# A table load ahead of the gelu, scores that wait for their own keys, and a last stage in four tiles

## The diff under test

Three things change. (1) The tiny exponential that loads ScalarE's table at the head of a step becomes a function that takes the table's function, and a gelu of one column of a constant is put behind the exponentials of each step that has a gelu; it writes a second column of `spare`. (2) The scores of query block n wait for the transposed keys and copied values number n + 1 of their pass, in place of the last ones; the small block waits for the last ones itself. (3) In layer 1 the last down projections, the final norm and the output go over four tiles of 343, 343, 214 and 128 columns.

```diff
-             (1, 1): pairs(LAYER[1]["cut"]), (2, 0): pairs(LAYER[1]["fcut"])}
+             (1, 1): pairs(LAYER[1]["cut"]), (2, 0): pairs([384, 727, 1070, 1284, 1412])}
...
     def beside_act(nm, k, ready, step):
         n, j = divmod(k, 4)
-        if k < 12:
+        nt = len(TILES[nm])
+        if n < nt:
             norm_act_square(nm, n, j, ready)
         if n and j == 0:
             norm_act_root(nm, n - 1)
-        if n == 3:
+        if n == nt:
             for c4 in range(4):
-                step(2, c4)
+                step(n - 1, c4)
...
             if qs[n] == "small":
                 q = nxt()
                 at_bank["s", p, n, 0] = q
+                pe.wait_ge(*at("k_T", (l, p, len(kvs) - 1)))
+                pe.wait_ge(*at("v_copy", (l, p, len(kvs) - 1)))
                 pe.wait_ge(*at("cache_in", (l, p)))
...
-            if n == 0:
-                pe.wait_ge(*at("k_T", (l, p, len(kvs) - 1)))
-                pe.wait_ge(*at("v_copy", (l, p, len(kvs) - 1)))
+            pe.wait_ge(*at("k_T", (l, p, n + 1)))
+            pe.wait_ge(*at("v_copy", (l, p, n + 1)))
...
-        def act_exp_table():
-
-            act.activation(out=spare[:, :], in_=eps[:, 0:1], func=AF.Exp)
+        def act_table(func):
+
+            k = 0 if func == AF.Exp else 1
+            act.activation(out=spare[:, k:k + 1], in_=eps[:, 0:1], func=func)
...
                 if inside(t - 3):
-                    act_exp_table()
+                    act_table(AF.Exp)
                 if inside(t - 2):
                     act_qT(*pn(t - 2))
                 if inside(t - 3):
                     act_exp(*pn(t - 3))
+                    if gv_at(t) or u_at(t):
+                        act_table(AF.Gelu_apprx_tanh)
                 if gv_at(t):
                     act_gelu(*gv_at(t))
...
+        last = TILES[nm_next] if l else tiles
+        nl = len(last)
+
         def pe_last(m, ti):
 
-            a, z = tiles[ti]
+            a, z = last[ti]
...
-            for k in range(12):
+            for k in range(4 * nl):
                 for m in range(4 * (k % 4), 4 * (k % 4) + 4):
                     pe_last(m, k // 4)
                 beside_pe(nm_next, k)
-            beside_pe(nm_next, 12)
+            beside_pe(nm_next, 4 * nl)
...
         def final_dve(n, c4):
-            a, z = tiles[n]
+            a, z = last[n]
             if c4 == 0:
                 dve.wait_ge(*at("nrm_rs", (nm_next, n)))
-            if n == 2 and c4 in AT_ONCE:
+            if n == nl - 1 and c4 in AT_ONCE:
...
-                for n, (a, z) in enumerate(tiles):
+                for n, (a, z) in enumerate(last):
                     for c4 in range(4):
-                        sp.wait_ge(*(at("fin_z", c4) if n == 2 and c4 in AT_ONCE else at("fin_y", (n, c4))))
+                        sp.wait_ge(*(at("fin_z", c4) if n == nl - 1 and c4 in AT_ONCE else at("fin_y", (n, c4))))
                         sp.dma_start(out=y_o[:, 4 * c4:4 * c4 + 4, a - f0:z - f0],
                                      in_=xT[:, 4 * c4:4 * c4 + 4, xc(a):xc(z)]).then_inc(*up("y_out", (n, c4), 16))
```

More of the change, by code:

```diff
@@ L470, in beside_dve @@
         n, j = divmod(k, 4)
-        if n == 3:
-            norm_dve_root(nm, 2)
+        if n == len(TILES[nm]):
+            norm_dve_root(nm, n - 1)
             for c4 in range(4):
-                step(2, c4)
+                step(n - 1, c4)
         elif n and j:
@@ L730, in attention @@
         qT = mem("qT", [128, 4, 128], BF16)
-        spare = mem("spare", [128, 1])
+        spare = mem("spare", [128, 2])
         kf, ks_, vf, vs_ = [mem("st_" + c, [128, 128]) for c in ("kf", "ks", "vf", "vs")]
@@ L1666, in pe_last @@
                 if m == 0 and g == 10:
-                    pe.wait_ge(*at("glu", (l, NFF - 1, ti)))
+                    pe.wait_ge(*at("glu", (l, NFF - 1, [f for f, (x, y) in enumerate(tiles) if x <= a < y][0])))
                 v = slab(s, 4)
@@ L1671, in pe_last @@
                                     gT[g % 2][:, k, fw(a):fw(z)], start=(g == 9 and k == 0), stop=(g == 10 and k == 3))
-                if m % 8 == 7 and ti == 2:
+                if m % 8 == 7 and ti == nl - 1:
                     done(s, "down_mm", (l, 10, m, ti))
@@ L1760, in act_side @@
                 act_silu(*part[-1])
-            for k in range(13):
-                ready = [("x_s2", (l, "dn", 10, k - 8))] if k >= 8 else [("down_add", (l, 10, 4 * (k % 4) + 3, k // 4))]
+            for k in range(4 * nl + 1):
+                end = 4 * nl - 4
+                ready = [("x_s2", (l, "dn", 10, k - end))] if k >= end else [("down_add", (l, 10, 4 * (k % 4) + 3, k // 4))]
                 beside_act(nm_next, k, ready, final_act if nm_next[0] == 2 else
@@ L1767, in dve_add @@
         def dve_add(g, m, ti):
-            dve_into_x(l, 80, m, at_bank["dn", g, m, ti], *tiles[ti], ("down_mm", (l, g, m, ti)),
+            dve_into_x(l, 80, m, at_bank["dn", g, m, ti], *(last if g == 10 else tiles)[ti], ("down_mm", (l, g, m, ti)),
                        ("down_add", (l, g, m, ti)))
@@ L1833, in dve_side @@
                 dve_gain(1, 0)
-            for k in range(13):
+            for k in range(4 * nl + 1):
                 ti, j = divmod(k, 4)
-                for m in range(4 * j, 4 * j + 4) if k < 12 else []:
+                for m in range(4 * j, 4 * j + 4) if ti < nl else []:
                     dve_add(10, m, ti)
-                if ti == 2:
-                    dve_samples(l, 80, ("down_add", (l, 10, 4 * j + 3, 2)), (l, "dn", 10, j), 4 * j, 4 * j + 4)
+                if ti == nl - 1:
+                    dve_samples(l, 80, ("down_add", (l, 10, 4 * j + 3, ti)), (l, "dn", 10, j), 4 * j, 4 * j + 4)
                 beside_dve(nm_next, k, final_dve if nm_next[0] == 2 else
@@ L1890, in sp_side @@
             if l == 1:
-                for n, (a, z) in enumerate(tiles):
+                for n, (a, z) in enumerate(last):
                     for c4 in range(4):
-                        sp.wait_ge(*(at("fin_z", c4) if n == 2 and c4 in AT_ONCE else at("fin_y", (n, c4))))
+                        sp.wait_ge(*(at("fin_z", c4) if n == nl - 1 and c4 in AT_ONCE else at("fin_y", (n, c4))))
                         sp.dma_start(out=y_o[:, 4 * c4:4 * c4 + 4, a - f0:z - f0],
                                      in_=xT[:, 4 * c4:4 * c4 + 4, xc(a):xc(z)]).then_inc(*up("y_out", (n, c4), 16))
-                sp.wait_ge(*at("y_out", (2, 3)))
+                sp.wait_ge(*at("y_out", (nl - 1, 3)))
                 sp.wait_ge(*at("keep_out", 1))
```

## The computation

```python
def block(x, c, ...):
    sh1, sc1, gt1, sh2, sc2, gt2 = split(silu(c) @ w_ada + b_ada, 6)
    h = rms_norm(x, g1) * (1 + sc1) + sh1
    q, k, v, gu, gv = split(h @ w_in)
    attn = swa(rope(q), rope(k), v, sinks)          # 128 previous keys and self
    gm = gelu(gu) * (W_s @ rms_norm(gelu(gv), gm_gain) + b)   # in chunks of 128
    x = x + gt1 * (concat(attn, gm) @ w_out)
    h2 = rms_norm(x, g2) * (1 + sc2) + sh2
    x = x + gt2 * ((silu(conv3(h2 @ w_gate)) * (h2 @ w_up)) @ w_down)
    return x
# D_MODEL 2048, D_FF 5632, 16 heads of 64, 4 kv heads
y = rms_norm(x, g_final)
```

## The kernel as it stood

| | |
|---|---|
| time, median of 3 runs | 3184.64 us (3181.59 to 3408.03) |
| the profiled execution: its own time / span | 3180.89 us / 3179.9 us |
| spans of the 8 cores | 3165.8 to 3179.9 us |
| TensorE busy | 2954.3 us (93%), mean granted clock 0.97 on the slowest core |
| VectorE / ScalarE / GpSimd busy | 1774.0 / 907.4 / 149.0 us |
| chain of work that ended last | TensorE 86%, DMA 7%, ScalarE 2%, VectorE 2% |
| layer 0, mixing steps, 195 to 335 us | TensorE busy 130.07 of 140 us |
| layer 1, mixing steps, 1915 to 2030 us | TensorE busy 102.61 of 115 us |
| y output: 12 transfers | 8.42 MB, issue to landing 5.0 / 10.6 / 17.1 us (min / median / max) |

### Profiler output for the unedited kernel

How to read it: one execution, slowest core, us unless ns; L and a number is a source line. 1 busy time by engine, 2 the same in 40 slices (tenths; PEclk the granted TensorE clock), 3 DMA queues, 4 the chain that set the end, 5 groups by cost and what they waited for, 6 DMA issues and landing times.

```text
span 3179.9 us, 59741 instructions; the slowest of 8 cores (3165.8 to 3179.9 us)
## 1 busy us (share of the span) xinstructions
PE 2954.3 (93%) x22076; PEld 1842.3 (58%) x22076; DVE 1774.0 (56%) x4436; ACT 907.4 (29%) x1959; POOL 149.0 (5%) x285
## 2 busy tenths in 40 slices
PE   2199899999999999999999898999999999999995
PEld 1155455656666666666666554566666666666663
DVE  0657753564555555555545687457455555555535
ACT  3247750151111111111113577505211111111124
POOL 0100000000000000000000000000000000000000
PEclk7599999999999999999999999999999999999998
DMA  9974579666866776667676812564884444334426
GB/s 230 168 122 83 84 139 210 105 123 113 140 107 100 120 118 102 113 106 127 107 123 99 152 30 34 109 155 73 139 138 74 73 80 75 71 70 79 80 42 107
DMA packets 59931, 343.46 MB, mean 108 GB/s; under 512 B 5592, under 2 KB 20216, under 8 KB 23808
## 3 DMA queue, kind: packets, MB, share of 16 engines
q0 software_dynamic: 40208, 286.64, 53.2%
q1 hardware_dynamic: 19440, 52.99, 6.8%
HBM read 607.30 MB, written 21.01 MB: 198 GB/s over the span
## 4 chain that ended last, share of the span: by engine, by line
PE 86%; DMA 7%; ACT 2%; DVE 2%; issue 1%; SPq 0%; DVEq 0%; ACTq 0%; POOL 0%; POOLq 0%
PE P L1686 21%; PE P L1698 21%; PE P L1649 17%; PE P L1397 7%; DMA ring<-w_all 6%; PE P L942 4%; PE P L809 4%; PE P L1670 3%; PE P L678 3%; PE P L777 2%; PE P L318 2%; DMA x_keep<-xT 1%; PE P L382 1%; ACT PT L1049 1%; PE P L921 1%
## 5 line engine op out<-in xcount | busy, mean ns | idle before, releaser
L1365 DVE SCALAR_TENSOR_TENSOR xT<-P,modT,xT 128x386 f32<-128x386 f32 (+5 forms) x1152 | 682.6, 595 | 540.3 <-PE P L1649 377.2
L1744 ACT ACTIVATE c<-P,table_s 128x386 f32<-128x386 f32 (+3 forms) x264 | 172.0, 653 | 1169.9 <-PE P L1686 1169.9
L1649 PE MATMUL P<-gT,ring 128*128 128x386 bf16 (+2 forms) x2784 | 488.4, 318 | 0.0
L1686 PE MATMUL P<-hT,ring 128*128 128x388 bf16 (+2 forms) x2928 | 484.3, 320 | 0.0
L1698 PE MATMUL P<-hT,ring 128*128 128x386 bf16 (+2 forms) x2928 | 479.0, 318 | 0.0
L1698 PEld LDWEIGHTS P<-hT,ring 128*128 128x128 bf16 x2928 | 285.5, 97 | 167.7
L1686 PEld LDWEIGHTS P<-hT,ring 128*128 128x128 bf16 x2928 | 285.2, 98 | 167.6 <-issue 2.6
L1649 PEld LDWEIGHTS P<-gT,ring 128*128 128x128 bf16 x2784 | 270.8, 97 | 161.0
L1793 DVE TENSOR_TENSOR gT<-c,P 128x386 bf16<-128x386 f32 (+2 forms) x264 | 140.9, 535 | 371.3 <-PE P L1698 337.5
L1686 PE MATMUL P<-hT,far 128*128 128x388 bf16 (+2 forms) x1296 | 213.5, 318 | 0.0
L1698 PE MATMUL P<-hT,far 128*128 128x386 bf16 (+2 forms) x1296 | 212.5, 317 | 0.0
(11 more groups left out here) (198 smaller groups left out, 3152.5 us busy)
## 6 DMA issues: line engine op xcount, KB each, us to landing
ring<-w_all POOLq DMA_DIRECT2D x210, 1024.0 KB, 14.8
far<-w_all POOLq DMA_DIRECT2D x52, 1024.0 KB, 13.1
away<-w_all POOLq DMA_DIRECT2D x10, 1024.0 KB, 12.0
xT<-x SPq DMA_DIRECT2D x4, 2320.0 KB, 45.8
xT<-x SPq DMA_DIRECT2D x2, 4060.0 KB, 25.2
y<-xT SPq DMA_DIRECT2D x8, 686.0 KB, 8.5
xT<-x_keep SPq DMA_DIRECT2D x1, 3605.0 KB, 18.3
xT<-x_keep SPq DMA_DIRECT2D x1, 3090.0 KB, 39.7
```

The costliest lines, as they stand in the source:

```text
L1365: ins = dve.scalar_tensor_tensor(out=xT[:, m, xc(a):xc(a) + p], in0=bank[b][:, 0:p], scalar=modT[:, l, gate + m, 0:1], in1=xT[:, m, xc(a): ...
L1649: ins = pe.matmul(bank[b][:, 0:z - a], v[:, k, (m % 8) * 128:(m % 8 + 1) * 128], gT[g % 2][:, k, fw(a):fw(z)], start=(k == 0), stop=(k == 3))
L1686: ins = pe.matmul(bank[b][:, 0:z - a + 2], v[:, k, :], hT[:, k, hc(a) - 2:hc(z)], start=(k == 0), stop=(k == NCH - 1))
L1744: act.activation(out=ring_c(fc, ti)[:, 0:p], in_=bank[b][:, 0:p], func=AF.Identity, bias=tab("cb", l * 44 + fc, l * 44 + fc + 1), scale=ta ...
```

## On the chip

Run time stayed within half a per cent, down by 0.34%.

The kernel with the change took 3172.53 us, median of 15 executions (3169.68 to 3669.16); the ratio to the kernel before is 0.9966, 95% interval 0.9958 to 0.9973. The kernel before took 3178.4 to 3668.94 us in its 15 executions beside these (median 3227.54). The ratio is a gain of 0.34%, 10.8 us of 3184.64 (8.6 to 13.4). A difference on undisturbed cores is that of the medians of their spans (95% interval by resampling executions).

A forecast was written before the change was run, and what follows sets the result against it. TensorE was taken to bound most of the span and the output transfers the end. Terms of 6 us (gelu), 2 us (keys) and 3 us (tail) summed to 11 us off 3184.6, giving 3173 us, range 3163 to 3187.

The forecast's parts named there:

- 6 us from the one-column gelu: Mixing stage: moving the gelu's table load was to save 6 us of TensorE's 15.6 us of waits for probability copies.
- 2 us from the scores that wait for their own keys: Mixing stage: scores waiting for their own keys were to save 2 us of the 4.0 us wait on the last small key block.
- 3 us from the four tiles: Tail: smaller last tiles, mainly through earlier release of the second tile's outputs, were to save 3 us.
- the load move into ScalarE's idle time: Mixing stage: the 1.28 us table load moves into the 2.02 us that ScalarE idles waiting for TensorE.
- the steps with key projections would give the gain back: Mixing steps that also project keys: ScalarE next idles 1.24 us for rotated keys, so only later steps pass the gain on.
- the output transfers set the end: Tail: final arithmetic stops at 3162.5 us, span is 3179.9; the remaining output moves at some 166 GB/s, about 27 us.
- hardly moves: Tail: VectorE, busy 25.8 of 30 us, gets 16 more additions and another reciprocal, so its end stays nearly unchanged.
- some of it: Output transfers: rows of 856 and 512 bytes in place of 1368 cost an unsized part of the earlier release's gain.
- The earlier release of the second tile: Tail: the second tile's outputs are released some 5 us earlier, since the third tile's steps are shorter.
- strongest way to the other side: Last transfers: cost by rows, 2048 extra on 4096, loses some 13 us more than gained; about 3190 us; no separate chance.

## Review

### Why the prediction was right in the sum and wrong in its terms

The prediction had 11 us less, 3173 us, as 6 us from the one-column gelu, 2 us from the scores that wait for their own keys and 3 us from the four tiles. Measured were 3172.53 us and 10.8 us by the ratio. The sum holds by luck: the gelu brought nearly 5 us more than its term, and the tiles brought none of their 3 us and cost up to about 1 us.

The main cause of the outcome is the one-column gelu: with it alone the kernel got 10.8 us shorter on cores at an undisturbed granted clock (9.5 to 12.3), as much as with the whole change. It moves a function table load of 1.28 us out of the chain of each later step of mixing, into time in which ScalarE was idle.

The gelu. The prediction had the load move into ScalarE's idle time. That the steps with key projections would give the gain back was right: ScalarE's wait for the rotated keys there grew from 1.24 to 2.44 us, and the steps stayed at 12.95 us. The failed step is the size, "6 us of the 15.6 us of copy waits". The estimate took the two waits of TensorE that the profile names after the copy of the probabilities (15.6 us) as what could be had, and less than half of it. With the one-column gelu alone they fell to 7.6 us, which is already a gain of 8.0. But the table load was in ScalarE's chain once in each late step, and shortening the chain shortens every wait fed by it: also those for a bank of the attention output (5.0 us before, gone with the gelu alone) and those for the last keys (from 4.0 to 1.7 us). New are 4.8 us of waits for the rotated queries of VectorE. 8.0, 5.0 and 2.3 us less 4.8 are 10.5 us, the measured gain but for 0.3. With the whole change the late steps went from 10.8 to 11.4 us down to 9.7 to 10.7 us, 0.4 to 1.1 us each (only the last of a pass, 9.15 us, grew, by 0.9), and with the gelu alone the pair of steps at the start of the second pass got another 1.7 to 1.8 us shorter in each layer. Counting the steps, and giving each up to the 1.28 us of the load, would have come nearer. The same trace had the numbers: ScalarE idle 2.03 us ahead of the load, and busy 82% in these steps.

The keys. Half of the 4.0 us of waits for the last small key block was taken as gain. The size came out near, and the half had no reason behind it. With the scores waiting for their own keys alone, each of the two waits of 2.0 us was replaced by one of 1.3 us for a bank that ScalarE was to empty, so 0.7 us in each layer, 1.4 in all, could be had; the cores gained 1.7 us (0.3 to 3.2). What the prediction left out is the next wait in the same queue: a wait whose successor ends almost as late is worth only the difference.

The tail. That the output transfers set the end was right: with a third of the output left out the cores ended 5.5 us earlier, while the arithmetic ended at the same moment. The failed step is "I count 3 us for the tail": four tiles alone changed nothing (+0.3 us, -1.2 to +1.3). Two terms were mis-sized. The claim that the end of the arithmetic "hardly moves" missed 2.1 us: TensorE waited 8.1 us for squares behind ScalarE's scalings, where it had waited 4.3 us, and the last down projections took 68.7 us from first to last matmul in place of 61.7 (four tiles alone). And the shorter rows cost more than the "some of it" of the prediction: cutting the third tile's rows of 1368 bytes into 856 and 512, with all else equal, cost 3.9 us (1.9 to 5.5), and the transfer rate after the arithmetic fell from 174 to 129 GB/s (two cores; medians of all cores 175 and 135). The earlier release of the second tile did come, by 6.7 us in place of some 5. What it is worth was not run by itself; as the three add up to nothing, it should be about what the other two take. The prediction's strongest way to the other side, 13 us if a transfer costs by its rows alone, had a mechanism that is there, at about three times its size: bytes and rows both count.

### What to carry to other kernels

Where an engine changes its function table in each step and then waits, put a tiny instruction of the next function ahead of the wait, and count its worth by steps: nothing in a step where the same engine next waits for something else, and up to nearly the whole load (here 1.1 of 1.28 us) in a step where its chain leads to the bottleneck's next instruction. A named wait is worth only what lies between it and the next thing that the same queue delivers. A smaller last tile shortens what follows the last matmul, but where the output's transfers set the end, judge it by the time of release and the bytes in a row, and look at whether the shorter matmuls still cover the other engines. Before two steps are compared by their time, see that their granted clock is the same.

### What was not expected of the hardware

Output rows of 856 and 512 bytes moved at 129 GB/s where rows of 1368 bytes moved at 174, with the DMA engines at a full busy share in both. The rate also depends on something outside the core: in the trace of before, core 6, whose last arithmetic ended at 3170.5 us of its own span (3148.7 to 3162.6 us on the others), had this window over its last transfers, where core 4 had 166 GB/s:

```profile
3167.00:3177.00 10.00, 0.00 (x0) 0.00 (x0) 3.48 (x8) 2.07 (x5) 0.00 (x0) 0.50 0.88 282
```

It ended 7.7 us after its arithmetic, where the median core took 17.2 us. With a third of the output left out, the cores wrote at 206 to 349 GB/s after their arithmetic, with the same rows of 1368 bytes. That cores share the rate of the writes fits both, but which cores share what was not tried.
